# Memory-key weight units in freed input buffers and a new loop order in the long attention of a fused decoder layer

### What is the reference?

```python
def one_block(args):                        # 128 query rows
    s = jnp.einsum('bhcqd,bhckd->bhcqk', q_blk, kh) * scale      # c = 0, 1
    s = jnp.where(causal, s, NEG_INF)
    p = jax.nn.softmax(s, axis=-1)
    a = p[:, :, 0] - lam * p[:, :, 1]
    return jnp.einsum('bhqk,bhkv->bqhv', a, vh)
...
mixed = jnp.concatenate([o_attn, o_pool], axis=-1) @ w_out[l]
x = x + _rmsnorm(mixed, norm_mix_post[l])
h = _rmsnorm(x, norm_cross_pre[l])
m = _rmsnorm(mem, norm_mem[l])
cq = (h @ w_cq[l]).reshape(B, S, CROSS_HEADS, CROSS_HEAD_DIM)
ckv = (m @ w_ckv[l]).reshape(B, MEM_LEN, 2, CROSS_HEADS, CROSS_HEAD_DIM)
```

### What was edited?

- Buffers: the first unit (0) and the third (2) of the memory keys are loaded into what were the high and low buffers of x tiles, at SIDE 4096; their high half goes to SIDE 2048 and their low half is written in place over the raw data. Units 1 and 3 use a raw buffer in WORK, the units after them are dealt anew, and the loads wait for other events accordingly.
- TensorE: in the loop over heads, all four differences of the head before stand between the two rows of scores, and the memory-key unit comes after the second scores (before: two differences, scores, unit, two differences). For head 0 the three differences left come before the second scores of head 1. The first scores of the long attention are made later, in one piece of three chunks. The last memory-key unit gets PSUM bank 0.
- ScalarE: `exps` can be given single chunks, and the copies of the differences are put between chunks. The first weight split moves ahead of the copies of head 0.
- VectorE: `low` and the low half of the memory keys come right behind the first maxima of a head, and `combine` comes before the gains of the attention output. The normalisation of the memory is made in one piece ahead of the last key rotation.

```diff
@@ -65,7 +65,7 @@
 RAWS = 3
-EARLY_RAWS = (2, 3, 2, 3, 2, 3)
+EARLY_RAWS = (2, 0, 2, 0, 1, 0, 3)
 KEY_SLOT = RING + 1
@@ -258,7 +258,7 @@
                 enumerate(((WORK, 8192), (WORK, 10240), (SIDE, 4096), (SIDE, 2048)))]
-        ring_place = ((KEYS, 8192), (KEYS, 12288), (WORK, 0), (WORK, 12288), (WORK, 4096), (WORK, 8192))
+        ring_place = ((KEYS, 8192), (KEYS, 12288), (WORK, 0), (WORK, 12288), (WORK, 4096), (SIDE, 2048))
         ring_hi = [place(f"ring_hi{s}", region, at, UNIT, dtype=F32R) for s, (region, at) in enumerate(ring_place)]
@@ -396,7 +396,7 @@
         WIDE_BANK = {"mix": (0, 4), "co": (6, 0), "down": (2, 4)}
-        TALL_BANK = {"ck": (2, 2, 2, 2), "cv": (6, 7, 4, 5), "cq": (4, 5, 6, 7), "up": (0, 1, 6, 7)}
+        TALL_BANK = {"ck": (2, 2, 2, 0), "cv": (6, 7, 4, 5), "cq": (4, 5, 6, 7), "up": (0, 1, 6, 7)}
         XT_BANK = (((2, 3), (0, 1)), ((2, 3), (4, 5, 6, 7)))
@@ -513,13 +513,17 @@
                 def unit_load(j):
-                    if j <= 1:
-                        sp.wait_ge(v_mm, TILES - 2 + j)
-                    elif j <= 5:
+                    if j == 0:
+                        sp.wait_ge(v_mm, TILES - 2)
+                    elif j == 1:
+                        sp.wait_ge(v_mm, TILES)
+                    elif j == 2:
+                        sp.wait_ge(step_mm, 1)
+                    elif j == 6:
+                        sp.wait_ge(step_mm, CH - 1)
+                    elif j < 6 and j != HEADS:
                         sp.wait_ge(ring_lo_done, j - 1)
-                    elif j <= 7:
-                        sp.wait_ge(step_mm, CH - 1)
-                    else:
+                    elif j > 6:
                         sp.wait_ge(ring_lo_done, j - RAWS + 1)
@@ -668,7 +672,7 @@
 
-                def exps(row):
+                def exps(row, ns=None):
                     h, r, c = row
@@ -680,7 +684,7 @@
                         act.wait_ge(mT_lo_done, 2)
-                    for n in range(CHUNKS[r]):
+                    for n in ns or range(CHUNKS[r]):
                         bank = CHUNK_BANK[first_chunk(i) + n]
@@ -726,7 +730,7 @@
                     if j <= 1:
-                        act.wait_ge(v_mm, TILES)
+                        act.wait_ge(v_mm, TILES - 1 + j)
                     elif j < CH:
@@ -820,37 +824,40 @@
                 v_copy(TILES - 2)
+                split(0)
                 value_copy((0, 1, 0))
-                exps((1, 1, 0))
+                exps((1, 1, 0), (0, 1))
                 value_copy((0, 1, 1))
+                exps((1, 1, 0), (2,))
+                value_copy((0, 1, 2))
                 v_copy(TILES - 1)
-                split(0)
-                value_copy((0, 1, 2))
+                exps((1, 1, 0), (3,))
                 value_copy((0, 1, 3))
-                exps((1, 1, 1))
                 act.wait_ge(o_copied, 1)
...
                     o_squares(0, head)
+                exps((1, 1, 1))
                 split(1)
...
 
-                for h in range(2, HEADS + 1):
-                    if h == HEADS:
-                        split(HEADS)
-                        tall_high("ck", h - 1, ckT_hi[:, 2 * h - 2:2 * h], ck_hi_done)
+                for h in range(2, HEADS):
                     value_copy((h - 1, 1, 0))
...
                     value_copy((h - 1, 1, 1))
-                    if h < HEADS:
-                        exps((h, 1, 0))
-                        if h == HEADS - 1:
-                            split(h)
-                        exps((h, 1, 1))
-                        if h < HEADS - 1:
-                            split(h)
-                        tall_high("ck", h - 1, ckT_hi[:, 2 * h - 2:2 * h], ck_hi_done)
+                    exps((h, 1, 0), (0,))
                     value_copy((h - 1, 1, 2))
+                    exps((h, 1, 0), (1,))
                     value_copy((h - 1, 1, 3))
+                    exps((h, 1, 0), (2, 3))
+                    split(h)
+                    exps((h, 1, 1))
+                    tall_high("ck", h - 1, ckT_hi[:, 2 * h - 2:2 * h], ck_hi_done)
+                split(HEADS)
+                tall_high("ck", HEADS - 1, ckT_hi[:, 2 * HEADS - 2:], ck_hi_done)
+                value_copy((HEADS - 1, 1, 0))
+                o_copy(HEADS - 2)
+                for n in range(1, CHUNKS[1]):
+                    value_copy((HEADS - 1, 1, n))
                 for j in range(HEADS + 1, HEADS + 4):
@@ -1216,14 +1223,12 @@
                 k_low(TILES - 3)
-                row_max((0, 1, 0), range(2))
                 dve.wait_ge(memT_in, 16)
                 dve.wait_ge(spread_copied, 2)
-                m_norm(range(KD // 2))
+                m_norm(range(KD))
                 rotate_key(TILES - 1)
                 k_low(TILES - 2)
-                row_max((0, 1, 0), (2,))
-                m_norm(range(KD // 2, KD))
+                row_max((0, 1, 0), range(3))
                 k_low(TILES - 1)
@@ -1246,25 +1251,21 @@
 
-                row_max((1, 1, 0))
-                row_max((1, 1, 1))
-                low(0)
-                combine(1, 1)
-                o_mean_square(*normed(1))
-                o_gain(*normed(1))
-                low(1)
-                ck_low(0)
-                for h in range(2, HEADS):
+                for h in range(1, HEADS):
                     row_max((h, 1, 0))
-                    o_mean_square(*normed(h))
+                    low(h - 1)
+                    if h >= 2:
+                        ck_low(h - 2)
+                    if h >= 2:
+                        o_mean_square(*normed(h))
                     row_max((h, 1, 1))
-                    o_gain(*normed(h))
+                    if h == 1:
+                        o_mean_square(*normed(h))
                     if h == HEADS - 1:
...
                     combine(h, 1)
-                    if h < HEADS - 1:
-                        low(h)
-                    ck_low(h - 1)
+                    o_gain(*normed(h))
+                ck_low(HEADS - 2)
                 low(HEADS)
@@ -1559,10 +1560,9 @@
                 last.then_inc(spread_mm, 1)
-                scores((0, 1, 0), range(2))
                 keys(TILES - 1)
                 k_transpose(TILES - 2)
-                scores((0, 1, 0), (2,))
+                scores((0, 1, 0), range(3))
                 vals(TILES - 3, first)
@@ -1643,30 +1643,28 @@
 
-                differences(0, (1,))
+                differences(0, (1, 2, 3))
                 pe.wait_ge(v_copied, TILES)
                 scores((1, 1, 1))
-                differences(0, (2, 3))
                 pe.wait_ge(mT_lo_done, 2)
...
                     scores((h, 1, 0))
-                    differences(h - 1, (0, 1))
+                    differences(h - 1, range(CHUNKS[1]))
                     scores((h, 1, 1))
...
                     tall("ck", h - 1, mT_hi, mT_lo)
-                    differences(h - 1, (2, 3))
-                pe.wait_ge(ck_lo_done, HEADS - 1)
+                pe.wait_ge(exp_done, first_chunk(ROW[HEADS - 1, 1, 1]))
                 tall("ck", HEADS - 1, mT_hi, mT_lo)
...
                 pe.wait_ge(exp_done, TOTAL_CHUNKS)
+                pe.wait_ge(ck_lo_done, CH)
                 wide("mix", MIX_ORDER[0], y_hi, y_lo, MIX_ORDER[0] % 2 * 2, True)
                 pe.wait_ge(o_normed, HEADS + 1)
-                pe.wait_ge(ck_lo_done, CH)
                 for r in range(2):
```

### What does the profiler show before the change?

The page is one execution under the profiler, slowest core; times in us unless marked ns, Lnnn a source line. Parts: engine busy times, 40 slices in busy tenths (PEclk is TensorE's granted clock), DMA queues, the critical chain, the costliest instruction groups (busy, mean ns, idle before and its releaser), DMA issues.

```text
span 612.8 us, 8685 instructions; the slowest of 8 cores (604.5 to 612.8 us)
## 1 busy us (share of the span) xinstructions
PE 590.8 (96%) x3496; PEld 523.7 (85%) x3496; DVE 370.6 (60%) x539; ACT 309.0 (50%) x507; POOL 34.9 (6%) x83
## 2 busy tenths in 40 slices
PE   6999699999999999998999999999999999999996
PEld 6888598888888887787898999988899998998994
DVE  3678536655666568587836875655774554645624
ACT  4588422343655545665754673644654634435422
POOL 0004000100000010000000210001000100000001
PEclk8999989999999999998999999999999999999999
DMA  8995314322233232221568465251376355454301
GB/s 219 315 298 186 112 40 159 133 85 75 71 107 112 74 141 70 68 73 66 173 235 280 139 213 200 104 195 44 136 266 253 138 207 205 143 235 174 138 0 68
DMA packets 26455, 91.14 MB, mean 149 GB/s; under 512 B 7952, under 2 KB 8976, under 8 KB 19632
## 3 DMA queue, kind: packets, MB, share of 16 engines
q1 hardware_dynamic: 26416, 90.60, 43.0%
HBM read 89.54 MB, written 1.05 MB: 148 GB/s over the span
## 4 chain that ended last, share of the span: by engine, by line
PE 80%; DVE 7%; SPq 5%; DMA 4%; ACT 2%; issue 1%; POOL 0%; DVEq 0%; POOLq 0%; ACTq 0%
PE banks L151 23%; PE banks L152 23%; PE banks L153 23%; DMA x_raw<-in_xT 4%; PE banks L1494 3%; PE banks L1474 2%; PE banks L1484 2%; PE banks L1475 1%; ACT e_b L685 1%; SPq L446 1%; SPq L482 1%; DVE w_lo L968 1%; DVE banks L1077 1%; PE banks L1451 1%; DVE e_b L1100 1%
## 5 line engine op out<-in xcount | busy, mean ns | idle before, releaser
L1238 DVE TENSOR_TENSOR ring_lo<-raws,ring_hi 128x2048 fp32r<-128x2048 f32 x52 | 117.6, 2288 | 34.8 <-ACT ring_hi L739 34.8
L151 PE MATMUL banks<-w_lo,x_hi 128*128 128x512 f32 x256 | 102.9, 402 | 4.0 <-DVE w_lo L968 4.0
L153 PE MATMUL banks<-w_hi,x_lo 128*128 128x512 f32 x256 | 100.9, 394 | 0.0
L152 PE MATMUL banks<-w_hi,x_hi 128*128 128x512 f32 x256 | 100.8, 394 | 0.0
L739 ACT ACTIVATE ring_hi<-raws 128x2048 fp32r<-128x2048 f32 x52 | 97.9, 1914 | 4.3 <-DMA raws<-in_stream 2.2
L151 PE MATMUL banks<-hT_lo,ring_hi 128*128 128x256 f32 x304 | 86.0, 283 | 0.0
L153 PE MATMUL banks<-hT_hi,ring_lo 128*128 128x256 f32 x304 | 86.0, 283 | 0.0
L152 PE MATMUL banks<-hT_hi,ring_hi 128*128 128x256 f32 x304 | 86.0, 283 | 0.0
L151 PEld LDWEIGHTS banks<-w_lo,x_hi 128*128 128x128 f32 x256 | 48.8, 191 | 13.7 <-issue 4.1
L151 PEld LDWEIGHTS banks<-hT_lo,ring_hi 128*128 128x128 f32 x304 | 58.3, 192 | 0.6
L152 PEld LDWEIGHTS banks<-hT_hi,ring_hi 128*128 128x128 f32 x304 | 58.3, 192 | 0.6
(11 more groups left out here) (219 smaller groups left out, 1156.9 us busy)
## 6 DMA issues: line engine op xcount, KB each, us to landing
raws<-in_stream SPq DMA_DIRECT2D x52, 1024.0 KB, 5.2
x_raw<-in_xT SPq DMA_DIRECT2D x16, 512.0 KB, 4.5
x_row<-in_x SPq DMA_DIRECT2D x16, 512.0 KB, 4.4
keys_raw<-in_w_in SPq DMA_DIRECT2D x12, 512.0 KB, 9.5
keys_raw<-in_w_in SPq DMA_DIRECT2D x8, 256.0 KB, 8.9
own_raw<-in_own_xT SPq DMA_DIRECT2D x4, 288.0 KB, 12.5
own_rows<-in_own_x SPq DMA_DIRECT2D x1, 1024.0 KB, 8.8
x_row<-in_mem SPq DMA_DIRECT2D x2, 512.0 KB, 3.2
```

Source lines behind the costliest of these rows:

```text
L151: pe.matmul(out, w_hi, x_lo, start=start, stop=False)
L152: pe.matmul(out, w_hi, x_hi, start=False, stop=False)
L153: return pe.matmul(out, w_lo, x_hi, start=False, stop=stop)
L1238: dve.tensor_tensor(ring_lo[ring_slot(j)], raws[raw_slot(j)], f32(ring_hi[ring_slot(j)]), ALU.subtract).then_inc(ring_lo_done, 1)
```

### What were the times without the change?

| what | value |
|---|---|
| time, median of 3 runs | 614.52 us (614.04 to 614.62) |
| the profiled execution's own time | 614.8 us |
| its span on the slowest core (core 3 of 604.5 to 612.8) | 612.8 us |
| TensorE matmul (PE) busy | 590.8 us, 96% |
| VectorE (DVE) busy | 370.6 us, 60% |
| ScalarE (ACT) busy | 309.0 us, 50% |
| chain that ended last, by engine | PE 80%, DVE 7%, SPq 5%, DMA 4%, ACT 2% |
| `low` (L1238) | 52 times, 2288 ns each |
| `split` (L739) | 52 times, 1914 ns each |

### What was predicted before the run?

TensorE was taken to bound the long attention. Waits of 4.6 us plus 1.6 us of clock make 6.2 us; less 2 us of new waits that is 4.2 us, so 614.5 becomes 610.3 us, range 607.0 to 613.5.

### Did it help?

Faster: a run takes 1.3% less time than it did.

The changed kernel takes 607.23 us (median of 4 runs, 602.03 to 609.1); the kernel before, in the same comparison, takes 614.28 us (613.66 to 614.62). The ratio is 0.9872 with a 95% interval of 0.9836 to 0.9909: faster by 1.28%, or about 7 us.

The account below looks back on a forecast made before the run.

Parts of the forecast that it names:

- second scores of head 2: Long attention, head 2: TensorE's 2.3 us wait for an exponential that frees a score bank could be given back.
- three longest waits of TensorE: Long attention: TensorE waits of 2.3, 1.2 and 1.1 us, 4.6 us together, all addressed by the change.
- lowered clock: Behind the 2.3 us wait in head 2: mean grant 0.89 over 15 us, about 1.6 us to regain.
- new waits: ScalarE, third difference's copy behind the first exponential: 1 to 2 us in head 2, half in head 3, about 2 us.
- copy of the last values (`v_all`) and first memory-key unit: Long attention: TensorE waits of 1.2 us for the last value copy and 1.1 us for the unit's low half could go.
- wait list: TensorE in the long attention: outside a few waits never idle, so only those waits and the clock can give time.
- strongest way to a slower time: Heads 2 and 3: late copies hold TensorE 3 us each, clock falls 1.6 us each; near 617.5 us; slower 0.08.

### Why the prediction had the direction right and the size too small

The main cause of the measured gain of about 7 us (614.28 to 607.23 us) is that TensorE is no longer held up by late partners in the long attention: the way from its first transpose to the first product of the mixing matrix falls from 63.7 us at full clock, or 64.9 us on the six cores whose clock fell in it, to 58.55 us, and 0.7 us more goes ahead of it. Together that is 5.9 us, or 7.1 us with the clock. The two largest parts are the second scores of head 2 (4.9 to 1.93 us) and the first memory-key unit, which starts 2.6 us earlier. All that follows the start of the mixing matrix took about 294.2 us in both kernels.

The prediction took the three longest waits of TensorE, 4.6 us, and a lowered clock of 1.6 us as what could be had, set 2 us of new waits against them, and came to 4.2 us and 610.3 us. Direction and mechanism were right, and the median of 607.2 us came 3 us below the forecast; the terms of the sum were mis-sized, and two were put at nothing (the right column is read from the traces of both kernels):

| us | predicted | measured |
|---|---|---|
| second scores of head 2 | -2.3 | -3.0 (4.9 to 1.93 at full clock) |
| copy of the last values (`v_all`) and first memory-key unit | -1.2 - 1.1 | -2.6 (first unit 11.8, then 9.2 us behind the first transpose) |
| second scores of head 3 | none | -0.6 (2.52 to 1.92) |
| scores and memory norm ahead of the stage | none | -0.7 (26.95 to 26.23) |
| lowered clock | -1.6 | -1.15 on six cores, 0 on two |
| new waits | +2 | +1.2 |

Without the clock the right column makes 5.7 us; the remaining 0.2 us lies in the memory-key units and the first scores of head 3, about 0.1 us each. Only the clock erred the other way, since it gave back 1.15 us or nothing and not 1.6 us, which hid a part of the miss. That the time fell 0.3 us outside the range rather than just inside it is chance, since the cores reach the stage with a scatter of 9.5 us; that the sum was too small is not, for the way itself shows 5.9 to 7.1 us against 4.2.

**The wait list was taken for the whole cost.** This is the step that failed most: the prediction said that, outside a few waits, TensorE is never idle, so that only those waits and the clock could give time back. That left out 1.3 us in the second scores of heads 2 and 3, which had no listed idle time. A wait is listed only where the trace shows TensorE idle. In the kernel before, the second scores of head 3 show no idle time:

```profile
295.26 0.47 PE L1474 MATMUL banks<-kst,q 128*128 128x512 f32 x1
295.57 0.40 PE L1475 MATMUL banks<-kst,q 128*128 128x512 f32 x1
295.87 0.50 PE L1474 MATMUL banks<-kst,q 128*128 128x512 f32 x1
296.20 0.40 PE L1475 MATMUL banks<-kst,q 128*128 128x512 f32 x1
296.54 0.50 PE L1474 MATMUL banks<-kst,q 128*128 128x512 f32 x1
```

Yet a pair of score matmuls starts every 0.67 us, which is the pace of the exponentials that free the banks (ScalarE starts one every 0.66 us):

```profile
295.05 0.68 ACT L685 ACTIVATE e_b<-banks,attention_small 128x512 f32<-128x512 f32 x1
...
295.71 0.69 ACT L685 ACTIVATE e_b<-banks,attention_small 128x512 f32<-128x512 f32 x1
```

In the changed kernel a pair takes 0.46 us:

```profile
277.86 0.40 PE L1475 MATMUL banks<-kst,q 128*128 128x512 f32 x1
278.09 0.40 PE L1476 MATMUL banks<-kst,q 128*128 128x512 f32 x1
278.33 0.39 PE L1475 MATMUL banks<-kst,q 128*128 128x512 f32 x1
```

The 2.3 us wait of head 2 was the visible part of 3.0 us for the same reason: behind it the remaining three pairs took 1.92 us at full clock, 0.64 us each. The list was not even used whole: it also had 0.4 and 0.2 us of waits for the low half of keys, just ahead of the stage, and the prediction put the edit there at nothing. With only that edit taken back out of the changed kernel, both waits returned and 0.7 us with them. The Trainium skill, "Perfetto Trace Analysis", section "Identifying the Most-Contended Engine", says that the busy share of matmuls is not a good measure of how close a kernel is to its peak, because pipelined instructions look smaller in the trace. The trace agrees that the share tells little: the same 3496 matmuls were busy for 590.8 us before and for 589.3 us after, 96% and 97% of a span that fell by 6.0 us.

**The clock was priced from the mean grant.** A mean grant of 0.89 over 15 us, which makes 1.6 us, mixes the two levels, 1.00 and 0.50 (2.4 and 1.2 GHz). On core 3 the clock was full throughout the wait and at the lower level from about 279.4 to 282.8 us, behind it. Part of that stretch fell on scores that went at the pace of the exponentials anyway, where a slower TensorE costs less: 0.6 us in these scores (5.53 against 4.90 us) and 0.6 us in the memory-key unit behind them (6.36 against 5.73 us). Two of the eight cores kept the full clock behind the same wait, and their way to the mixing matrix is 1.15 us shorter: that is its price.

```profile
275.00:290.00 15.00, 13.22 (x95) 11.89 (x96) 11.42 (x25) 9.35 (x21) 0.55 (x1) 1.00 0.12 50
```

This is one of the two (core 7 of the kernel before; the third figure from the end is the grant, 1.00), beside 0.89 on the slowest core in the same stretch.

**The new wait was foreseen and came at about half its size.** The prediction put 1 to 2 us in head 2 and half of that in head 3 for a copy that now stands behind the first exponential. It costs 0.9 us of listed wait in head 2 and none in head 3; the four differences together take 6.55 and 5.74 us, where two pairs took 5.54 us, so 1.2 us in all. The maxima of head 2 began right behind the gains, as the prediction had them.

**The strongest way to a slower time did not occur, but it is real.** It was that copies in line behind late exponentials hold TensorE up, with the clock falling again, which the prediction put at 617.5 us, 3 us more than before. With the new order of TensorE and ScalarE alone, without that of VectorE, this happened: waits of 2.0 and 2.6 us for the copies, another of 1.9 to 2.4 us for a bank that the prediction did not have, a lowered clock behind one of them on every core, 68.65 to 70.33 us to the mixing matrix and 617.26 us beside 611.16 us before, a loss of 6.1 us. With VectorE's order alone, the second scores of head 2 fell to 2.5 us, but the way only to 63.0 us, since a copy behind the weight split took 1.1 us back. The gain belongs to the combination: taken back one at a time from the changed kernel, the order of TensorE and ScalarE costs 1.57 us, the new order of head 1 with its early weight split 1.7 us, and the part ahead of the stage 0.7 us. That is 4.0 of the 5.9 us; taking VectorE's order alone, or the new buffers alone, out of the changed kernel was not tried, so their shares stay open.

### What carries over to other kernels?

Price a wait by the length of the whole stretch against what the same instructions take where nothing holds them (here 4.9 us against 1.9 us for eight score matmuls), not by the idle time that is listed; look also for stretches without any idle time whose starts are spaced at another engine's pace. An order of work on several in-order engines is one decision: a copy put behind an exponential is only good if the engine ahead of the exponential is early too, so check each engine's line for what now stands in front of it.

### What did the runs show of the hardware that was not expected?

The same wait of 2.3 us, at the same place of the same program, was followed by a lowered clock on six cores and not on the other two (64.9 against 63.7 us to the mixing matrix). In the changed kernel, whose longest wait there was 0.9 us, and in the kernel with VectorE's order alone, with 1.2 us, all eight cores kept the full grant in this stretch. With the order of TensorE and ScalarE alone, which has waits of 2.0, 2.6 and 1.9 to 2.4 us there, the grant fell to one half on every core: behind the first wait on one core, behind the second on five (that one among them) and behind the third on the other three. So waits of 2.0 to 2.6 us were followed by a lowered clock on some cores and not on others; what decides between them is not shown.
